# A kernel of five mixer and feed-forward blocks: the low parts of the weights are written over the raw weights, in a ring of six buffers

## The diff under test

The separate WL buffers go. There is a ring of six raw buffers, and WL is the same memory seen as fp32r: the low part of a slot is written over the raw words that it is made from. The load of slot n now waits until TensorE is done with slot n - 6. It covers only the columns that the slot uses (512 KB or 768 KB where a slot is narrower). Because a buffer's index has to be known when the program is built, and 16 or 20 slots of a loop body are no multiple of six, the SSD loop of six groups becomes two iterations of three groups on each engine, and the loop of three fox bodies is written out. The loads are written as runs that match the periods of the stages; the first loads of slots 2 to 5 wait for nothing. VectorE has one more drain at the end of the feed-forward loop. The same renaming of indices in other helpers is left out below, and so are the same loop changes on ScalarE and VectorE.

```diff
-RAWS = 2
+RING = 6
...
-    def half(self):
-        assert self.step % 2 == 0
-        return At(self.first // 2, self.step // 2, self.it)
+    def over(self, k):
+        assert self.step % k == 0
+        return At(self.first // k, self.step // k, self.it)
...
-    raw = sb("raw", [P, RAWS, SLOT])
+    with ExitStack() as loads:
+        raw = sb("raw", [P, RING, SLOT], F32, loads)
+    WL = sb("WL", [P, RING, SLOT], F32R)
     WH = sb("WH", [P, PARTS, SLOT], F32R)
-    WL = sb("WL", [P, PARTS, SLOT], F32R)
...
-    raw_loaded = [sem(f"raw_loaded{i}") for i in range(RAWS)]
+    raw_loaded = [sem(f"raw_loaded{i}") for i in range(RING)]
...
-        wait(act, raw_loaded[n.first % RAWS], n.half().times(16), 16)
+        wait(act, raw_loaded[n.first % RING], n.over(RING).times(16), 16)
         wait(act, slots_used, n, 1 - PARTS)
         at = slice(0, slot_width(n))
-        nc.scalar.activation(WH[:, n.first % PARTS, at], raw[:, n.first % RAWS, at], ACT.Copy).then_inc(hi_ready, 1)
+        nc.scalar.activation(WH[:, n.first % PARTS, at], raw[:, n.first % RING, at], ACT.Copy).then_inc(hi_ready, 1)
...
-        nc.vector.tensor_tensor(WL[:, n.first % PARTS, at], raw[:, n.first % RAWS, at],
+        nc.vector.tensor_tensor(WL[:, n.first % RING, at], raw[:, n.first % RING, at],
...
-            ins = nc.gpsimd.tensor_tensor(WL[:, n % PARTS, at], raw[:, n % RAWS, at],
+            ins = nc.gpsimd.tensor_tensor(WL[:, n % RING, at], raw[:, n % RING, at],
...
-        place = n.first % PARTS
+        place, low = n.first % PARTS, n.first % RING
         wh = WH[:, place, 0:chunks * width].rearrange("p (k n) -> p k n", k=chunks)
-        wl = WL[:, place, 0:chunks * width].rearrange("p (k n) -> p k n", k=chunks)
+        wl = WL[:, low, 0:chunks * width].rearrange("p (k n) -> p k n", k=chunks)
...
-        with pe.Fori(1, SSD_GROUPS - 1) as it:
-            claims.loop(it, (4, 3))
-            group(At(0, 1, it), At(1, 16, it), False, False)
-            claims.end(SSD_GROUPS - 2)
+        with pe.Fori(0, (SSD_GROUPS - 2) // 3) as it:
+            claims.loop(it, (12, 9), 0)
+            for i in range(1, 4):
+                group(At(i, 3, it), At(1 + 16 * i, 48, it), False, False)
+            claims.end((SSD_GROUPS - 2) // 3)
...
-        with pe.Fori(1, 4) as it:
-            claims.loop(it, (4, 4))
-            body(At(0, 4, it), At(FOX_SLOT - 3, 20, it), False)
-            claims.end(3)
+        for b in range(1, 4):
+            body(At(4 * b), At(FOX_SLOT - 3 + 20 * b), False)
...
+        dve.drain()
...
-        def load_shared(n):
-            sp.dma_start(raw[:, n % RAWS, 0:SLOT // 2], a["stream"][n, :, 0:SLOT // 2]).then_inc(raw_loaded[n % RAWS], 16)
+        def load(n):
+
+            width = slot_width(n)
+            if n.it is not None or n.first >= RING:
+                wait(sp, slots_used, n, 1 - RING)
+            source = a["stream"][n.first:n.first + 1] if n.it is None else a["stream"][bass.ds(n.value(), 1)]
+            sp.dma_start(raw[:, n.first % RING, 0:width],
+                         source[:, :, 0:width].rearrange("s p n -> (s p) n")).then_inc(raw_loaded[n.first % RING], 16)
+
+        def load_each(first, after):
+            for n in range(first, after):
+                load(At(n))
+
+        def load_run(first, period, count):
+            with sp.Fori(0, count) as it:
+                for s in range(period):
+                    load(At(first + s, period, it))
 
         load_x(0)
-        for n in range(RAWS):
-            load_shared(n)
+        load_each(0, 2)
         load_x(1)
-        for n in range(RAWS, 2 * RAWS):
-            sp.wait_ge(lo_ready, n - RAWS + 1)
-            load_shared(n)
-        with sp.Fori(2, SLOTS // RAWS) as it:
-            for s in range(RAWS):
-                sp.wait_ge(lo_ready, it * RAWS + (s + 1 - RAWS))
-                sp.dma_start(raw[:, s, :], a["stream"][bass.ds(it * RAWS + s, 1), :, :].rearrange("s p n -> (s p) n")).then_inc(raw_loaded[s], 16)
-        sp.wait_ge(lo_ready, SLOTS - RAWS)
-        sp.dma_start(raw[:, (SLOTS - 1) % RAWS, :], a["stream"][SLOTS - 1]).then_inc(raw_loaded[(SLOTS - 1) % RAWS], 16)
+        load_each(2, 17)
+        load_run(17, 48, (SSD_GROUPS - 2) // 3)
+        load_each(113, 119)
+        load_run(119, 12, 18)
+        load_each(335, MIX_SLOT + 8)
+        load_run(MIX_SLOT + 8, 12, MIX_HEADS // 2 - 1)
+        load_each(CROSS_SLOT - 4, FFN_SLOT)
+        load_run(FFN_SLOT, 12, 11)
```

More of the change, by code:

```diff
@@ L736, in products_across @@
         wait(pe, lo_ready, n, 1)
-        place = n.first % PARTS
+        place, low = n.first % PARTS, n.first % RING
         wh = WH[:, place, :].rearrange("p (k n) -> p k n", k=4)
-        wl = WL[:, place, :].rearrange("p (k n) -> p k n", k=4)
+        wl = WL[:, low, :].rearrange("p (k n) -> p k n", k=4)
         for k in ks:
@@ L784, in half_products @@
         wait(pe, lo_ready, n, 1)
-        place = n.first % PARTS
+        place, low = n.first % PARTS, n.first % RING
         wh = WH[:, place, 0:chunks * N].rearrange("p (k n) -> p k n", k=chunks)
-        wl = WL[:, place, 0:chunks * N].rearrange("p (k n) -> p k n", k=chunks)
+        wl = WL[:, low, 0:chunks * N].rearrange("p (k n) -> p k n", k=chunks)
         at = slice(tt * P, tt * P + P)
@@ L852, in narrow_products @@
         wait(pe, lo_ready, n, 1)
-        place = n.first % PARTS
+        place, low = n.first % PARTS, n.first % RING
         wh = WH[:, place, :].rearrange("p (k n) -> p k n", k=KC)
-        wl = WL[:, place, :].rearrange("p (k n) -> p k n", k=KC)
+        wl = WL[:, low, :].rearrange("p (k n) -> p k n", k=KC)
         for k in range(KC):
@@ L1245, in ssd_scalar @@
         group(At(0), At(5), True, False)
-        with act.Fori(1, SSD_GROUPS - 1) as it:
-            group(At(0, 1, it), At(1, 16, it), False, False)
+        with act.Fori(0, (SSD_GROUPS - 2) // 3) as it:
+            for i in range(1, 4):
+                group(At(i, 3, it), At(1 + 16 * i, 48, it), False, False)
         group(At(SSD_GROUPS - 1), At(1 + 16 * (SSD_GROUPS - 1)), False, True)
@@ L1256, in nwg @@
             return nw[:, 4 * g.first + k:4 * g.first + k + 1]
-        return nw[:, bass.ds(g.it * 4 + (4 * g.first + k), 1)]
+        return nw[:, bass.ds(g.times(4).plus(k).value(), 1)]
     def ssd_vector(dve):
@@ L1303, in heads @@
                 return x[:, g.first * E8 + lo:g.first * E8 + lo + n]
-            return x[:, bass.ds(g.it * E8 + (g.first * E8 + lo), n)]
+            return x[:, bass.ds(g.times(E8).plus(lo).value(), n)]
         def wide(x):
@@ L1394, in group @@
             else:
-                xs = bass.ds(g.it * 4, 4)
+                xs = bass.ds(g.times(4).value(), 4)
                 for j in range(2):
-                    nc.vector.tensor_copy(cwg[:, :, 4 + j:5 + j], cw[:, :, bass.ds(g.it + (32 + 8 * j), 1)])
+                    nc.vector.tensor_copy(cwg[:, :, 4 + j:5 + j], cw[:, :, bass.ds(g.plus(32 + 8 * j).value(), 1)])
             nc.vector.tensor_copy(cwg[:, :, 0:4], cw[:, :, xs])
@@ L1518, in ssd_vector @@
         group(At(0), At(5), True, False)
-        with dve.Fori(1, SSD_GROUPS - 1) as it:
-            group(At(0, 1, it), At(1, 16, it), False, False)
+        with dve.Fori(0, (SSD_GROUPS - 2) // 3) as it:
+            for i in range(1, 4):
+                group(At(i, 3, it), At(1 + 16 * i, 48, it), False, False)
         group(At(SSD_GROUPS - 1), At(1 + 16 * (SSD_GROUPS - 1)), False, True)
@@ L1879, in fox_scalar @@
         body(At(0), At(FOX_SLOT), True)
-        with act.Fori(1, 4) as it:
-            body(At(0, 4, it), At(FOX_SLOT - 3, 20, it), False)
+        for b in range(1, 4):
+            body(At(4 * b), At(FOX_SLOT - 3 + 20 * b), False)
         last_heads_scalar(act, FOX_HEADS - 1, "fox", MLA_SLOT - 4, 2)
@@ L1950, in fox_vector @@
         body(At(0), At(FOX_SLOT), True)
-        with dve.Fori(1, 4) as it:
-            body(At(0, 4, it), At(FOX_SLOT - 3, 20, it), False)
+        for b in range(1, 4):
+            body(At(4 * b), At(FOX_SLOT - 3 + 20 * b), False)
         last_heads_vector(dve, FOX_HEADS - 1, "fox", MLA_SLOT - 4, 2, layer_norm(2))
```

## The program it belongs to

```python
h = x
for i in range(4):                       # ssd, fox, mla, s5
    out = mixer[i](h, ...)               # h @ w_in, a mixer of its own, y @ w_out
    h = layer_norm(ALPHA * h + out, ln_g[i], ln_b[i])
x = h
x = x + mixed_attention(rms_norm_2(x, g_mix)) @ w_out
x = x + memory_cross_attention(rms_norm_2(x, g_cross), rms_norm_2(mem, g_mem), w_cq, w_ckv, w_co)
x = x + conv_glu_ffn(rms_norm_2(x, g_ffn), w_up, conv_w, conv_b, w_down)   # D_FF = 5632
return rms_norm_2(x, g_final)
```

## Baseline

| what | value |
|---|---|
| median of 3 runs | 3504.28 us (3501.07 to 3507.98) |
| the profiled execution's own time | 3513.42 us |
| its span in the profile | 3511.7 us |
| TensorE matmul busy | 3380.2 us (96%), 18278 matmuls |
| VectorE busy | 2385.8 us (68%) |
| ScalarE busy | 1550.6 us (44%) |
| DMA moved | 645.03 MB, 184 GB/s in the mean |
| granted TensorE clock, mean | 0.983 |

### Its profile

One profiled execution on the slowest core, in us unless ns is written; L12 is line 12 of the kernel. 1 busy time (PEld: TensorE's weight loads), 2 busy tenths in 40 slices (PEclk: granted clock), 3 DMA queues, 4 the chain that ended last, 5 costly groups with the idle time before them and its releaser, 6 DMA issues.

```text
span 3511.7 us, 48946 instructions
## 1 busy us (share of the span) xinstructions
PE 3380.2 (96%) x18278; PEld 2927.7 (83%) x18278; DVE 2385.8 (68%) x3140; ACT 1550.6 (44%) x1909; POOL 240.4 (7%) x273
## 2 busy tenths in 40 slices
PE   8899999999999998999999999999998999999998
PEld 7788888878888877887899988888997788888886
DVE  5777777775555666666799867666567766556655
ACT  3444444444444444443687654433433443443442
POOL 0000000010000013621100000000001100000000
PEclk9999999999999999999999999999999999999999
DMA  6455555545444443442433456656765455555553
GB/s 220 176 211 205 203 204 209 208 172 188 177 179 179 167 175 144 163 172 108 152 116 115 142 184 226 213 212 227 247 242 193 170 192 190 191 188 182 191 190 121
DMA packets 90903, 645.03 MB, mean 184 GB/s; under 512 B 10768, under 2 KB 10848, under 8 KB 13856
## 3 DMA queue, kind: packets, MB, share of 16 engines
q1 hardware_dynamic: 83376, 605.07, 47.9%
q0 software_dynamic: 7408, 38.33, 3.2%
HBM read 638.02 MB, written 5.32 MB: 183 GB/s over the span
## 4 chain that ended last, share of the span: by engine, by line
PE 62%; issue 16%; DVE 12%; DVEq 3%; ACT 2%; DMA 2%; POOL 1%; ACTq 0%; POOLq 0%; SPq 0%
PE banks L727 17%; PE banks L729 17%; PE banks L728 17%; DVE WL L694 4%; DMA raw<-in_stream 2%; DVE xc L1422 1%; ACT WH L686 1%; PE banks L745 1%; POOL WL L710 1%; PE banks L746 1%; PE banks L747 1%; PE banks L1065 1%; PE banks L1591 1%; DVEq L2664 1%; PE banks L3319 1%
## 5 line engine op out<-in xcount | busy, mean ns | idle before, releaser
L694 DVE TENSOR_TENSOR WL<-raw,WH 128x2048 fp32r<-128x2048 f32 (+2 forms) x565 | 1192.2, 2113 | 663.4 <-ACT WH L686 651.5
L686 ACT ACTIVATE WH<-raw 128x2048 fp32r<-128x2048 f32 (+2 forms) x575 | 1019.5, 1775 | 1093.9 <-DMA raw<-in_stream 699.0
L727 PE MATMUL banks<-WH,XH 128*128 128x512 f32 (+2 forms) x2784 | 1063.6, 382 | 39.7 <-POOL WL L710 10.6
L729 PE MATMUL banks<-WH,XL 128*128 128x512 f32 (+2 forms) x2784 | 1038.9, 373 | 0.0
L728 PE MATMUL banks<-WL,XH 128*128 128x512 f32 (+2 forms) x2784 | 1038.2, 373 | 0.0
L727 PEld LDWEIGHTS banks<-WH,XH 128*128 128x128 f32 x2784 | 531.3, 191 | 128.5 <-issue 35.3
L729 PEld LDWEIGHTS banks<-WH,XL 128*128 128x128 f32 x2784 | 530.7, 191 | 81.7
L728 PEld LDWEIGHTS banks<-WL,XH 128*128 128x128 f32 x2784 | 531.5, 191 | 77.9 <-issue 1.3
L727 PE MATMUL banks<-WH,YH 128*128 128x512 f32 x976 | 387.1, 397 | 3.2 <-DVE YL L2766 3.0
L729 PE MATMUL banks<-WH,YL 128*128 128x512 f32 x976 | 380.4, 390 | 0.0
L728 PE MATMUL banks<-WL,YH 128*128 128x512 f32 x976 | 380.3, 390 | 0.0
(11 more groups left out here) (442 smaller groups left out, 3587.4 us busy)
## 6 DMA issues: line engine op xcount, KB each, us to landing
raw<-in_stream SPq DMA_DIRECT2D x571, 1024.0 KB, 4.8
gain<-in_gains POOLq DMA_DIRECT2D x9, 1024.0 KB, 5.1
arow<-acs_scratch POOLq DMA_DIRECT2D x8, 1024.0 KB, 4.9
offs<-in_ln_b POOLq DMA_DIRECT2D x4, 1024.0 KB, 8.7
acc<-in_x SPq DMA_DIRECT2D x2, 1024.0 KB, 7.1
raw<-in_stream SPq DMA_DIRECT2D x4, 512.0 KB, 6.5
turns_scratch<-trig POOLq DMA_DIRECT2D x16, 128.0 KB, 2.8
turns<-turns_scratch POOLq DMA_DIRECT2D x16, 128.0 KB, 2.4
```

Source lines behind the costliest of these rows:

```text
L686: nc.scalar.activation(WH[:, n.first % PARTS, at], raw[:, n.first % RAWS, at], ACT.Copy).then_inc(hi_ready, 1)
L694: nc.vector.tensor_tensor(WL[:, n.first % PARTS, at], raw[:, n.first % RAWS, at], WH[:, n.first % PARTS, at].bitcast(F32), ALU.subtract).t ...
L727: nc.tensor.matmul(out, xh[:, k0 + k, at], wh[:, k, lo:hi], start=start, stop=False)
L729: ins = nc.tensor.matmul(out, xl[:, k0 + k, at], wh[:, k, lo:hi], start=False, stop=stop)
```

## Timing with the edit

Faster: a run takes 1.4% less time than it did.

The changed kernel takes 3457.47 us in the median (3457.07 to 3458.62), the kernel before 3502.68 us beside it (3500.6 to 3507.98): the ratio is 0.9862, with a 95% interval of 0.9849 to 0.9876, and the medians differ by 45.2 us.

The account below looks back on a forecast made before the run. The prediction took TensorE to bound the kernel and summed 3504 - 9 (mix stage) - 8 (turns of stages) = 3487 us, with a range of 3467 to 3504 us.

Parts of the forecast that it names:

- TensorE bounds the kernel, in the SSD stretch nothing is to be won: SSD stretch: TensorE is busy 174.75 of 175 us, and ring, loads and splits have slack, so no gain there.
- I count half of the 17.3 us, about 9: Mix stage: TensorE idles 11.5 and 5.8 us in two windows; loads starting earlier win about 9 us.
- the turns of stages, 8 us: Turns between stages: loads of about 5 us on the last-ending chain start earlier, 8 us for all together.
- 512 or 768 KB in place of 1024: Mix stage: loads move fewer KB, named beside the earlier release for the about 9 us; no size of its own.
- the loops written out, zero: Loops on the engines: a few jumps go away and code to be fetched is added, put at zero.
- counter-case of 3520 us: SSD and fox stages: straight-line code brings some 15 gaps, ring gives nothing; about 3520 us; slower by over 0.2%: 0.09.
- 13.1 us of gaps before weight loads: Mix stage: TensorE's weight loads already show 13.1 us of "issue" gaps in 13 places, about 1 us each.
- the in-place low part costs VectorE nothing more: VectorE: writing the low part in place should cost what the low part did before.

## Looking back

### Why the prediction missed

The forecast was 3487 us, between 3467 and 3504: faster, by 17 us. The kernel took 3457.5 us against 3502.7 (ratio 0.9862, 0.9849 to 0.9876). The direction was right, and so was the release of the loads as the mechanism; the size was less than half.

**Main cause of the gain.** The load of a slot no longer waits until VectorE has written the low part of the slot two back; TensorE's leaving of the slot six back lets it go. With that release alone put back, six buffers and small loads kept, the kernel took 3499.6 us: 42 of the 45 us were gone (39 by the means). With the loads alone put back to full width it took 3459.0 us. With both put back it took 3506.8 us, the time of before. A release by TensorE one slot later took 3469.7 us: some 12 to 15 us are the mere later start of the load, 25 to 30 that it stood behind VectorE's in-order work, which itself waits for TensorE.

**Step: TensorE bounds the kernel, in the SSD stretch nothing is to be won.** Right: with its loop written out the middle of the SSD stage took 513.2 us as before, and the loops of fox and feed-forward did not move by more than 0.1 us.

**Step: "I count half of the 17.3 us, about 9" for the mix stage.** This term, half of TensorE's idle time in two windows of the attention stage "mix", failed. The stage, with its first products, went from 471.9 to 438.4 us in the traces, 33.5 less, of which about 5 are scatter of the clock: with release and full loads put back it took 467.1 us. Three things were too small. The two windows, 350 us, were taken for the stage; over the whole 471.9 us TensorE was idle 27.3 us, not 17.3. Of that not half but more than three quarters went (6.3 us are left). And the clock was left out: behind gaps TensorE's granted clock was at its lower level of 1.2 GHz (0.50 of full from 2302.1 to 2305.5 us, behind a gap of 2.61 us; 0.97 in the mean over the stage), and it was 1.00 after, so that the same matmuls took 12.5 us less busy time than before, and 7.0 less than with release and full loads put back. The row of before from 2275 to 2450 us had shown it, with a clock of 0.96 beside 1.00 for a stretch without gaps. That row alone was worth 0.04 of 175 us, 7 us. The Trainium skill ("TensorE: Matmul & The Clock Gate", section "HAM oscillation — how this bites in real kernels") states the cost as the throttled time times one less 1.2/2.4. The traces agree: over the whole kernel 25 us of clock not granted went away, and 26.7 us of busy time.

**Step: the turns of stages, 8 us.** The start was not in the sum and gave 11.4 us (139.8 to 128.4), of which 10.9 came back with the old release. The turns and all the rest gave 17.9 us in the two traces, about twice the term. The traces overstate both, as the profiled execution of before was 10.7 us above its median: measured from the trace with release and full loads put back, the start gives 8.6 us and the rest 13.7.

**Step: 512 or 768 KB in place of 1024.** It was named as one of two causes in the mix stage. Under the new release it was worth 1.5 us, with the DMA engines at 0.70 in the mix stage instead of 0.55; only under the old one, where the load's length is part of the chain, some 7 to 10 us.

**Step: the loops written out, zero.** They cost 7.0 us in the middle of the SSD stage (513.2 to 520.2), from one gap of 4.36 us at TensorE's jump back and the lower clock behind it. With the six groups written out wholly the stage took 513.2 us again and the kernel 3450.8 us, 6.7 less. The fox stage, written out wholly by the change, did not move. The forecast's counter-case of 3520 us rested on gaps in straight-line code; straight code cost nothing, the half-unrolled loop did. Its evidence, 13.1 us of gaps before weight loads with no releaser shown, was misread at least in its largest piece: the gap of 2.88 us that ends at 2341.8 us stands beside TensorE's own wait of 2.46 us for VectorE, so it is that wait and not a gap of straight-line code.

**Step: the in-place low part costs VectorE nothing more.** Right: 2114 ns against 2113.

### What to carry to other kernels

Ask of every load which engine's instruction lets it go, and what stands before that instruction in its engine's order. A buffer freed by a helper engine that also waits for the bottleneck closes a circle, and its loads stop while the DMA engines are idle; freed by the bottleneck engine itself, they run ahead. When you size TensorE's idle time, cut the whole stage at the same matmuls, and add the clock that the gaps cost: here it was 7 to 12.5 us on top of 21 us. The clock's share scatters from one execution to the next, so one trace of a kernel with gaps is not its median.

Unroll a loop wholly or leave its body short, and look at the jump back: here three groups to a body cost 7.0 us (2.6 with release and full loads put back), while a body of one group, or no loop at all, cost nothing.

### What the runs showed of the hardware

A loop body of three SSD groups cost TensorE 4.36 us at its jump back, and four blocks of instructions were fetched in the 8 us around it. The Trainium skill ("Runtime: NRT & Kernel Launch", section "Instruction fetch mechanics") says that a taken branch to a target outside the pages held forces a fetch before work goes on; the trace agrees for the long body, with 4.36 us. The body of one group had cost nothing: the middle of the stage has 0.8 us of idle time in all with its jumps, and 0.8 us with none. The trace of the kernel before shows nothing to wait for: from 215 to 650 us, with the loop running, it fetches no instructions, where the kernel after fetches 28 blocks from 215 to 640 us. Straight-line code was fetched as well, in 25 blocks, at no cost to TensorE.

The price of the same jump was not fixed. With the loads released by the low part again it was 1.5 us, and 1.77 us with full loads besides, against 4.2 to 4.4 us in the three kernels with that loop whose loads TensorE releases. During the gap the DMA engines were busy for 0.98 of the time in the changed kernel (372.5 to 377 us), and for 0.52 with both undone (381 to 383 us). That the fetch stood behind the weights' own traffic would fit this; no run shows it by itself.

Nor does a gap always cost clock. In the trace of before a gap of 1.95 us, at 2359.9 us, was followed by a stretch at 0.50 of full clock, and in the one with release and full loads put back a gap of 3.09 us, at 2296.8 us, by one at 1.00. The gaps of the two mix stages add up to nearly the same, 27.3 and 28.0 us, the busy times to 444.6 and 439.1 us. This goes with the scatter: the executions of the kernel before lie between 3495.8 and 3515.5 us, with a mean clock of 0.988 and 0.983, those of the kernel after between 3457.1 and 3458.6 us.
